# Three moves in the instruction order of a hybrid decoder layer: modulation loads, state-weight products, hT and retention loads

### Which function is being tuned?

```python
mod = jnp.einsum('bd,de->be', jax.nn.silu(c), w_ada) + b_ada
sh1, sc1, gt1, sh2, sc2, gt2 = jnp.split(mod[:, None, :], 6, axis=-1)
h = rms_norm(x, norm1_g) * (1 + sc1) + sh1
q, k, v, g, u, gate_r, gate_s = jnp.split(h @ w_in, IN_SPLITS, axis=-1)
ret, r_new = retention(rotary(q), rotary(k) * RET_DK ** -0.5, v, r0)     # chunks of 128 tokens
ret = rms_normalize(ret) * silu(g)
ssm = gelu(s5(u, ...))                                                   # diagonal state space model
ssm = ssm * sigmoid(ssm @ w_glu)
merged = sigmoid(gate_r) * (ret @ w_br) + sigmoid(gate_s) * (ssm @ w_bs)
x = x + gt1 * (merged @ w_out)
h2 = rms_norm(x, norm2_g) * (1 + sc2) + sh2
x = x + gt2 * (square(relu(h2 @ w_up)) @ w_down)
y = rms_norm(x, norm_f_g)
```

### Which lines change?

On GpSimd the two first `load_adaB` move behind the last 16-wide table and a new wait for the v, g weights. On VectorE `state_weights` moves from ahead of `ms4_1` to behind `retf_1`, and both halves of `decode_S5` now stand between those two. On SyncE `load_hT(2)`, `load_ret(0)` and `load_ret(1)` move from behind pass 1 to step 16, ahead of `store_yg`.

```diff
@@ dve_program, step T of pass 1
                 if T in MB_IT:
                     mod_B(MB_IT[T])
-                if T == PD + 2:
-                    decode_S5(True)
...
                 if T >= 1 and T - 1 != PD:
                     Rup_1(T - 1)
+                if T >= 1:
+                    ms4_1(T - 1)
+                if T == PD + 2:
+                    decode_S5(True)
+                    decode_S5(False)
+                if T >= 1:
+                    retf_1(T - 1)
                 if 1 <= T <= 4:

                     if T == 1:
                         e.wait_ge(d_kd, 16)
                     state_weights((T - 1) % 2, (T - 1) // 2)
                     assert steps[0] == N_CL + 3 * T, steps
-                if T >= 1:
-                    ms4_1(T - 1)
-                if T == PD + 2:
-                    decode_S5(False)
-                if T >= 1:
-                    retf_1(T - 1)
@@ pool_program
             front_rs(1)
+            rot_table(16)
+            e.wait_ge(d_row, 16)
+
+            e.wait_ge(d_wVG, 16)
             load_adaB(0)
             load_adaB(1)
-            rot_table(16)
-            e.wait_ge(d_row, 16)
@@ sp_program, step T of pass 1
                     if T == t:
                         store_uT(u)
+                if T == 16:
+                    load_hT(2)
+                    load_ret(0)
+                    load_ret(1)
                 if s_ended(T) is not None:
                     store_yg(s_ended(T))
...
-            load_hT(2)
-            load_ret(0)
-            load_ret(1)
             for T in range(NT):
```

### What does the profiler show before the change?

The page is one execution under the profiler, slowest core; times in us unless marked ns, Lnnn a source line. Parts: engine busy times, 40 slices in busy tenths (PEclk is TensorE's granted clock), DMA queues, the critical chain, the costliest instruction groups (busy, mean ns, idle before and its releaser), DMA issues.

```text
span 1189.4 us, 31754 instructions; the slowest of 8 cores (1175.5 to 1189.4 us)
## 1 busy us (share of the span) xinstructions
PE 1036.4 (87%) x12388; PEld 764.2 (64%) x12388; DVE 536.7 (45%) x1032; ACT 399.7 (34%) x880; POOL 259.1 (22%) x266
## 2 busy tenths in 40 slices
PE   0529577788979689999999999899999999999997
PEld 0416244454654578888888886577777777777773
DVE  4514666577687546774544431223333222232222
ACT  1204448745654324444344441122112222211110
POOL 2713533443444323432222220000000000000000
PEclk9959888887998889999999999999999999999999
DMA  9992347964593947334975599512222221122100
GB/s 173 173 173 77 90 92 144 198 138 83 126 190 77 163 114 183 108 115 141 220 189 154 137 178 216 124 46 81 81 83 80 78 66 63 63 69 71 59 28 35
DMA packets 115922, 139.21 MB, mean 117 GB/s; under 512 B 53032, under 2 KB 74152, under 8 KB 115776
## 3 DMA queue, kind: packets, MB, share of 16 engines
q0 software_dynamic: 26608, 45.62, 24.1%
q1 hardware_dynamic: 84272, 84.88, 24.0%
q10 hardware_dynamic: 4896, 6.69, 1.7%
HBM read 144.23 MB, written 38.54 MB: 154 GB/s over the span
## 4 chain that ended last, share of the span: by engine, by line
PE 73%; DVE 8%; DMA 7%; issue 4%; POOL 3%; another core or an unknown queue 2%; SPq 1%; ACT 1%; DVEq 0%; POOLq 0%; ACTq 0%
PE PS L1061 17%; PE PS L1075 17%; PE PS L954 5%; PE PS L914 5%; PE PS L932 5%; DMA arena<-w_down 4%; PE PS L641 3%; PE PS L621 3%; PE PS L980 3%; PE PS L999 2%; DVE arena L1431 2%; DMA arena<-xin 2%; PE PS L651 2%; PE PS L1091 1%
## 5 line engine op out<-in xcount | busy, mean ns | idle before, releaser
L1061 PEld LDWEIGHTS PS<-arena 128*128 128x128 bf16 x4352 | 244.3, 98 | 3.5
L1061 PE MATMUL PS<-arena 128*128 128x128 bf16 x4352 | 245.8, 219 | 0.0
L1075 PE MATMUL PS<-arena 128*128 128x512 bf16 x960 | 209.5, 379 | 0.0
L1075 PEld LDWEIGHTS PS<-arena 128*128 128x128 bf16 x960 | 93.3, 98 | 110.0
L1390 ACT ACTIVATE arena<-PS 128x512 bf16<-128x512 f32 x136 | 77.7, 594 | 125.6 <-PE PS L1061 85.7
L1147 ACT ACTIVATE arena<-PS,arena 128x128 bf16<-128x128 bf16 x256 | 93.1, 481 | 71.0 <-PE PS L595 55.6
L2209 POOL TENSOR_TENSOR arena<-arena 128x1 f32<-128x1 f32 x17 | 9.3, 549 | 477.0 <-DVE arena L1963 465.3
L1929 DVE TENSOR_TENSOR arena<-arena 128x512 bf16<-128x512 bf16 x136 | 56.4, 423 | 113.2 <-ACT arena L1390 112.2
L1956 DVE TENSOR_TENSOR arena<-PS,arena 128x1024 f32<-128x1024 f32 x16 | 19.6, 1224 | 187.4 <-PE PS L1075 171.2
L1398 ACT ACTIVATE arena<-arena 128x1024 bf16<-128x1024 f32 x16 | 16.9, 1057 | 253.0 <-DVE arena L1959 253.0
L641 PE MATMUL PS<-arena 128*128 128x512 bf16 x272 | 67.0, 403 | 22.4 <-DMA arena<-w_in 22.4
(11 more groups left out here) (200 smaller groups left out, 1519.5 us busy)
## 6 DMA issues: line engine op xcount, KB each, us to landing
arena<-xin SPq DMA_DIRECT2D x34, 512.0 KB, 7.1
x1d<-arena SPq DMA_DIRECT2D x17, 512.0 KB, 4.4
arena<-x1d SPq DMA_DIRECT2D x17, 512.0 KB, 4.4
arena<-w_in POOLq DMA_DIRECT2D x4, 2048.0 KB, 28.2
arena<-w_ada POOLq DMA_DIRECT2D x8, 1024.0 KB, 11.6
arena<-w_up POOLq DMA_DIRECT2D x8, 1024.0 KB, 12.5
arena<-w_down POOLq DMA_DIRECT2D x4, 2048.0 KB, 44.7
yout<-arena SPq DMA_DIRECT2D x16, 512.0 KB, 2.9
```

Of the source, the lines that this page charges most:

```text
L1061: ins = e.matmul(bank(2 + i % 4)[:, fi * 128:(fi + 1) * 128], lhsT=wup[k][:, f * 128:(f + 1) * 128], rhs=hT2[T % 2][:, k, :], start=k == 0 ...
L1075: ins = e.matmul(bank(b + hf), lhsT=hid2[T % 2][:, f, :], rhs=wdn(f)[:, hf * 512:(hf + 1) * 512], start=i == 0, stop=i == 31)
```

### What were the times without the change?

| | |
|---|---|
| time, median of 3 runs (lowest to highest) | 1188.07 us (1187.91 to 1192.34) |
| profiled execution: time / span | 1190.95 us / 1189.4 us |
| spans of the 8 cores | 1175.5 to 1189.4 us |
| TensorE busy | 1036.4 us (87%) |
| VectorE / ScalarE / GpSimd busy | 45% / 34% / 22% |
| TensorE idle before v, g products, ended by a DMA of `w_in` | 22.4 us |
| TensorE idle before `branch_r` of pass 2, ended by a DMA of `retd` | 12.3 us |

### What did the forecast say?

TensorE was taken as busy for 87% of the span, the change acting where it waits, with VectorE becoming the limit in steps 2 to 4. Sum: 1188 + 2.5 - 7 - 1 - 4.5 = 1178 us, range 1169 to 1187.

### Faster or slower?

Faster: a run takes 0.98% less time than it did.

| | before | after |
|---|---|---|
| time, median of the runs (lowest to highest) | 1190.2 us (1187.91 to 1192.47), 4 runs | 1178.72 us (1178.08 to 1178.98), 3 runs |
| ratio of after to before, 95% interval | | 0.9902 (0.988 to 0.9923) |
| profiled execution: time / span | 1190.95 / 1189.4 us (core 3) | 1178.98 / 1177.4 us (core 2) |
| spans of the 8 cores | 1175.5 to 1189.4 us | 1161.9 to 1177.4 us |

The kernel is 1.0% faster, clear of the interval.

What follows compares the result with a forecast made beforehand.

Steps and rivals of the forecast that it cites:

- The products of steps 2 to 4: Steps 2 to 4: moved behind the scaled row, state-weight products no longer delay GpSimd's root; 3 us gained per step, 9 in all.
- The product of step 1: Step 1: state-weight product, hidden under GpSimd's last table before, becomes exposed when moved; about 2 us lost.
- the products' terms: Steps 1 to 4: state-weight products moved behind the scaled row; 9 us gained, about 2 exposed, net gain about 7.
- The start: Kernel start: GpSimd's stand for weights makes v, g begin 5 us late, u's wait absorbs about half; cost 2 to 3 us.
- the step that neither load would land sooner: Start: modulation blocks were already issued behind the v, g and u weights, so neither was expected to land sooner; no gain.
- The loads of hT and the retention rows: Start of pass 2: moved ahead of the S5 store, they land in time; 4 to 5 of 12 us gained.
- The exchange of one wait for another: Pass 2: retention-row wait goes, but S5 rows read back land no sooner for the gate product; only 4 to 5 us remain.
- The decoder products of step 10: Step 10: moving the decoder product on VectorE gives 1 us more.
- The case named as the strongest way to be slower: Rotation behind products costs TensorE 3 us in each of four steps, start 5 us, loads gain nothing; kernel takes 1200 us.

### Why was the prediction right, and where its steps were not?

The time was forecast as 1178 us and measured as 1178.72. The main cause of the gain was named in advance and is shown: VectorE's state-weight products had stood ahead of the scaled retention row that TensorE's modulation product waits for. With that part of the change alone the kernel took 0.9922 (0.9902 to 0.9943) of the time before, and with that part undone the rest of the change took 1.0008 (0.9981 to 1.0035). Part of that gain goes with the granted clock: with VectorE's order alone the cores' mean span fell by 7.9 us, but by 5.3 us (1182.3 to 1177.0) among those whose mean granted clock was 0.94 or more, and fewer cores lay below that. The other two moves show no gain by themselves: the modulation blocks alone gave 1.0018 (0.9982 to 1.0054), the loads of hT and the retention rows alone 1.0024 (0.9999 to 1.0049). But the terms were mis-sized, and that the sum came out within 1 us is in part luck: their errors cancelled, and it started from 1188 us, where the kernel before then took 1190.2.

**The products of steps 2 to 4 (forecast: 9 us gained).** The mechanism is as forecast: out of the way of the small row, they let the modulation product start. GpSimd's root waited 9.76 us behind the products and waits 0.84 now, and VectorE has become the limit, with a 2.55 us wait of TensorE for its mask. From the first modulation product to the v, g products of step 6 the mean core takes 70.8 us instead of 75.9. So this term is 5.1 us, a little over half of the forecast. A part of it isn't waiting: the modulation products of steps 3 and 5 took 3.57 us on every core and take 1.90 now. The windows of core 3 before and of core 2 after give the granted clock (the column behind POOL's), ahead of the product of step 3 and in it:

```profile
core 3: us, PE busy (x) PEld busy (x) DVE busy (x) ACT busy (x) POOL busy (x), PEclk, DMA share, GB/s
145.90:151.40 5.50, 0.03 (x1) 0.01 (x1) 3.36 (x8) 2.32 (x5) 1.04 (x1) 0.79 0.46 145
151.40:155.00 3.60, 3.58 (x9) 1.05 (x10) 2.32 (x6) 0.00 (x0) 1.26 (x1) 0.50 0.02 2
```
```profile
134.60:139.30 4.70, 4.70 (x23) 2.03 (x20) 3.20 (x6) 2.89 (x9) 0.86 (x1) 0.72 0.87 184
139.30:141.30 2.00, 2.00 (x12) 0.76 (x10) 1.90 (x2) 1.73 (x2) 0.00 (x0) 1.00 1.20 182
```

Before, TensorE was idle for 5.5 us and the product then ran at 0.50, 1.2 GHz; after, TensorE was busy up to the product, which ran at 1.00, 2.4 GHz.

**The product of step 1 (forecast: hidden before under GpSimd's last table, exposed now, 2 us lost).** This step failed, and in sign. It had been hidden in time under that table (32 wide), but it slowed the table, and the table gates the first modulation product. The timelines of GpSimd and VectorE before (core 3):

```profile
113.51 13.49 POOL L2025 TENSOR_TENSOR arena<-arena 128x16 f32<-128x16 f32 x11
```
```profile
116.75 6.54 DVE L1431 TENSOR_TENSOR arena<-arena 128x1024 f32<-128x1024 f32 x3
```

and after (core 2), where VectorE's products come when the table is done:

```profile
106.15 9.70 POOL L2024 TENSOR_TENSOR arena<-arena 128x16 f32<-128x16 f32 x11
```
```profile
119.72 5.20 DVE L1431 TENSOR_TENSOR arena<-arena 128x1024 f32<-128x1024 f32 x3
```

The same 11 instructions of the table take 13.49 us beside the products and 9.70 us without them. It is so on every core of the eight traces: 13.49 to 13.59 us in the four kernels that keep this product where it was, 9.69 to 9.71 in the four that move it. So the first modulation product comes 3.8 us earlier, 17.4 us behind step 1's v, g products instead of 21.2. With the product of step 1 alone moved, this came out as 17.4 too, but the next interval grew to 23.0 us and the time was that of before (1.0002): the gain of one step is kept only because the products of the later steps moved as well. The Trainium skill, page "SBUF — State Buffer", section "Who interferes with whom", states that a VectorE instruction with two SBUF inputs contends with a GpSimd instruction that reads SBUF; the products and the table are such a pair, and the trace agrees. Together the products' terms are -8.9 us where -7 was forecast.

**The start (forecast: 2.5 us lost).** That TensorE would begin v, g 5 us behind its weights, for GpSimd now waits for them too, was right: the weights came at 75.2 us in the mean of the cores, TensorE began at 80.1. What failed is the step that neither load would land sooner. The u products now follow at once, in the mean at 85.5 us instead of 88.1, where before every core waited 2.0 to 6.8 us for u's weights. And the cores that were last are no longer so: in the five traces with the modulation blocks issued early, the last core had its v, g weights at 84.8 to 86.6 us; in the three with the blocks behind them it had them by 79.8. The v, g products of step 1 come 3.3 us earlier in the mean. What of this reaches the end isn't resolved: with the blocks put back the changed kernel took 0.9895 (0.9866 to 0.9923) of the time before, with them moved 0.9902 (0.988 to 0.9923). Why the late cores get their weights sooner is open: the change also takes 2 MB of other loads out of that stretch on all 8 cores, and no run separates the core's own blocks from the others'.

**The loads of hT and the retention rows (forecast: 4.5 us gained of a 12 us wait).** The exchange of one wait for another was right; the size was not. The wait for the retention rows, 12.27 us on the slowest core before, is gone. The S5 rows are stored and read back no faster, and TensorE now waits 7.2 to 12.1 us for them, so the S5 gate product comes 2.9 us earlier in the mean. What was not counted is the clock, on both sides. Before, the clock was low behind the wait for the retention rows, where the retention product took 3.57 us on every core (1.95 now), but it had risen again by the output product. Now the low clock falls on the S5 gate product and the output product: the first output product took 3.62 us on every core of the kernels without this move, and 4.14 to 5.73 us on the cores of the four with it. From the S5 gate product to the gate product of the next tile TensorE needs 14.8 us without the move and 16.5 to 17.0 with it, in the mean of the cores. This is the whole of the 2.1 us that are given back behind the S5 gate product: from there to the end the kernels with this move take 765.0 to 766.1 us, those without it 762.2 to 763.7 (three of them, the one with the modulation blocks alone not counted). So the term was 0.8 us instead of 4.5, and the loads alone come to 1.0024. The windows of core 3 before, in the retention product and in the output product, then of core 2 after, in the wait and in the two products behind it:

```profile
core 3: us, PE busy (x) PEld busy (x) DVE busy (x) ACT busy (x) POOL busy (x), PEclk, DMA share, GB/s
420.00:424.50 4.50, 3.79 (x37) 3.82 (x37) 1.49 (x3) 0.00 (x0) 0.00 (x0) 0.50 0.83 222
429.30:433.00 3.70, 3.70 (x20) 1.70 (x19) 0.69 (x1) 1.05 (x2) 0.00 (x0) 1.00 0.02 4
```
```profile
core 2: us, PE busy (x) PEld busy (x) DVE busy (x) ACT busy (x) POOL busy (x), PEclk, DMA share, GB/s
406.70:416.60 9.90, 0.35 (x7) 0.31 (x6) 1.49 (x4) 1.07 (x2) 0.00 (x0) 0.68 0.95 212
416.60:422.00 5.40, 5.37 (x16) 2.02 (x16) 0.69 (x1) 0.60 (x1) 0.00 (x0) 0.64 0.11 33
```

**Why the S5 rows come no sooner.** The store of the S5 outputs took 23.4 us to land before (core 3) and 24.5 us after (core 2), with the moved loads ahead of it. The DMA view of core 2 after, 400 to 408 us, where q0 carries GpSimd's weight loads and q1 SyncE's store of the S5 outputs and the load behind it:

```profile
DMA packets 1598, 1.74 MB, mean 218 GB/s; under 512 B 801, under 2 KB 807, under 8 KB 1597
...
q0 software_dynamic: 793, 1.62, 106.4%
q1 hardware_dynamic: 793, 0.10, 16.4%
```

Both queues moved 793 packets, q0 with 1.62 MB and q1 with 0.10 MB. On core 3 before, from 404 to 412 us, the counts were 652 and 651, with 1.30 and 0.08 MB. The small packets go one for one with the large ones, which explains why the store waits for the weights whatever stands ahead of it in its own queue; no run moved the weight loads to prove it. The Trainium skill, page "DMA: Bandwidth & Descriptors", section "Queues, rings and completion order", has the DMA engines take turns between queues packet by packet; the equal counts of the trace agree.

**The decoder products of step 10 (forecast: 1 us gained).** They bring nothing visible: from the v, g products of step 8 to those of step 12 the mean core takes 73.5 us before and 73.8 after. In step 10 TensorE's wait of 5.2 us for VectorE's mask became 3.2, but one of some 2.6 us for VectorE now stands behind it.

**What was not foreseen at the end.** Between step 6 and pass 2 the mean core loses 1.8 us. The slowest core after, core 2, loses far more there: from the v, g products of step 12 to pass 2 it takes 90.6 us where the other seven take 79.2 to 82.2. Its waits from 295 to 330 us:

```profile
PE PS L848 <- DMA arena<-ysd: 8.8, 1, 8.8
```

This is again a read-back of S5 rows, there beside the loads of the gate weights. It is 1.1 of the 1.8 us in the mean of eight cores, and without it core 2 (1177.4 us) would have ended ahead of core 7 (1176.2 us). Such waits, of 1.4 to 8.8 us, stand on 6 of the 24 cores of the three kernels with VectorE's new order, and on 1 of the 32 cores of four others (before, the loads alone, the product of step 1 alone, and both groups of loads without VectorE's order). So the new order seems to bring TensorE to these products before the rows are there, on some cores; what decides which was not tried.

The sum, in the mean of the cores of the two profiled executions: -3.3 (start), -8.9 (products), +1.8, -2.9 + 2.1 (loads), -11.2 in all. Forecast were +2.5, -7, -1 and -4.5, -10. The total was right because the start and the products gained more than forecast, by 5.8 and 1.9 us, and the loads and the stretch before them gained less, by 3.7 and 2.8. The case named as the strongest way to be slower, three us in each of four steps and five at the start with nothing gained, adds up to 1205 us and not to 1200.

### What carries over to other kernels?

Work that fits in time under another engine's work is not free if both read SBUF on VectorE and GpSimd: here three products that take 5.2 us with GpSimd idle took 6.54 us beside its table, and made the table 3.8 us longer. Put bulk work that nobody waits for behind the small instruction that others wait for, and do it in every step of the chain: one step alone only moved the wait. When a load is moved ahead of a store, look for who reads the store back, and count the lower clock at which TensorE works behind a long wait: here it fell on the output product, 3.62 us before and 4.14 to 5.73 with the loads moved.

### What did the runs show of the hardware?

- Packets of two DMA queues came in equal numbers, 793 to 793 in 8 us, with 0.10 MB on one side and 1.62 MB on the other. The issue of the next load on the queue with the small packets took 19.62 us, against 0.37 us for the store ahead of it.
- Eleven GpSimd instructions took 13.49 us beside three of VectorE, and 9.70 us without them; VectorE's three took 6.54 us beside them and 5.2 us when GpSimd was idle.
- The cores' mean granted clock differs by kernel on one chip. Of the cores' executions of the kernel before, 27% lay under 0.94, and 6% with VectorE's order alone (22 and 8 runs); on a second chip 34% of before and 62% of the change with VectorE's order put back (14 and 9 runs). With VectorE's order alone the mean span of the cores went from 1185.1 to 1177.2 us, 7.9 us, and the median time by 9.8. Among the cores at 0.94 and above alone it went from 1182.3 to 1177.0 us, 5.3 us; those below took 1192.6 us before. So 5.3 of the 7.9 us are there at the same level of clock, and the rest goes with fewer cores in the lower group. What sets this level for a core, and whether the new order does, was not tried.
